# Up projection by seven block products for eight, with its sums on GpSimd and VectorE

### What does this kernel compute?

```python
def depthwise_conv_centred(x, w, b):
    k = w.shape[0]
    pad = k // 2
    s = x.shape[1]
    xp = jnp.pad(x, ((0, 0), (pad, pad), (0, 0)))
    out = xp[:, 0:s] * w[0]
    for j in range(1, k):
        out = out + xp[:, j:j + s] * w[j]
    return out + b
...
def conv_ffn(hn, w_up, conv_w, conv_b, w_down):
    u = depthwise_conv_centred(hn @ w_up, conv_w, conv_b)
    gate, val = jnp.split(u, 2, axis=-1)
    return (jax.nn.gelu(gate, approximate=True) * val) @ w_down
...
    for l in range(DEPTH_2):
        mixed = hybrid_mixer(rms_norm(x, mix_pre_g[l]), w_in[l], mlstm_conv_w[l], mlstm_conv_b[l],
                             mlstm_gate_b[l], mlstm_head_g[l], w_out[l])
        x = x + rms_norm(mixed, mix_post_g[l])
        ff = conv_ffn(rms_norm(x, ffn_pre_g[l]), w_up[l], ffn_conv_w[l], ffn_conv_b[l], w_down[l])
        x = x + rms_norm(ff, ffn_post_g[l])
```

### What does the change do?

Chunks 2 to 21 of each layer no longer take 16 products with 256 moving columns. Tokens (two halves of 128), features (pairs of blocks) and outputs (gate and value) are seen as 2 by 2 blocks, and each feature pair is done in seven products of 128x128x128 with 128 moving columns, 28 for a chunk, by Winograd's form. GpSimd makes the three sums of weight blocks that this needs and the one that is put back into the ring, 4 operations of 128x512 for each chunk, one or two chunks ahead of TensorE. VectorE makes the four sums of token blocks once for each layer. A chunk now fills two PSUM banks (`up` and `upb`); ScalarE copies the first product to SBUF, and VectorE adds the products up in four operations (`up_totals`) into a tile in SBUF (`u_out`). The taps of ScalarE and VectorE read that tile in place of the PSUM bank. The sums of `hid` blocks for the down projection move from GpSimd to VectorE (`chunk_sums`), and VectorE's loop runs two steps behind for the product into `hid`.

```diff
@@ -270,7 +270,7 @@
     u += [("PT", l, 1, j) for j in range(4)] + [("mo", l, 1), ("hT", l, 1), ("O", l, 1)]
     u += [("mix", l, t, j) for t in tiles for j in range(2)]
     u += [("nT", l, 1, 0, j) for j in range(2)] + [("up", l, 0), ("up", l, 1)] + [("nT", l, 1, 1, j) for j in range(2)]
-    u += [("up", l, c) for c in range(2, FC)]
+    u += [(name, l, c) for c in range(2, FC) for name in ("upb", "up")]
     u += [("sum", l, 1), ("down", l, 0, 0), ("down", l, 0, 1), ("sum", l, 7), ("down", l, 1, 0), ("sum", l, 5), ("sum", l, 6), ("down", l, 1, 1)]
     if l + 1 < LAYERS:
         u += [("nT", l + 1, 0, 0, j) for j in range(2)]
...
@@ -2087,7 +2088,11 @@
     t_sums = Arena(mem.work, mqk_at).take(2, 3, 512)
     totals = Arena(mem.work, mqk_at).take(5, 512)
     assert aqk_at + 4 * SEVENS * P <= hid_at and SEVENS % 4 == 0 and SEVENS * 2 == FC - FC % 4 - 4
-    assert hid_at + FC * L <= mqk_at
+    assert hid_at + FC * L + 512 <= mqk_at and aqk_at + 5120 <= hid_at
+    x_sums = Arena(mem.work, xn_at).take(4, KC // 2, P)
+    u_sums = [Arena(mem.work, at).take(4, P) for at in (aqk_at + 4096, aqk_at + 4608, hid_at + FC * L, ex_at + 1536, ex_at + 2048, ex_at + 2560)]
+    u_sums = [u_sums[0:3], u_sums[3:6]]
+    u_out = [hm.rearrange("p t h n -> p (t h) n"), mem.gain.rearrange("p (a b) -> p a b", b=P)]
     R = Arena(mem.route)
     gs = R.take(1, L)[:, 0]
     SM = Arena(mem.small)
...
@@ -2112,7 +2117,21 @@
     def bank(*name):
         return psum[:, B.no(name)]
 
-    kinds = ("mix", "down")
+    def up_of(l, c, part):
+
+        if c < 2:
+            return bank("up", l, c)[:, part * L:(part + 1) * L]
+        return u_out[c % 2].rearrange("p a b -> p (a b)")[:, P + 4 * P * part:P + 4 * P * part + L]
+
+    def rope_done(l, n):
+        return rope_ready, l * (2 * NT + FC - 2) + n
+
+    def up_sums_done(l, c):
+        return rope_done(l, 2 * NT + c - 1)
+
+    def taps_of(l, c, first=False):
+        return tap_ready, l * (2 * FC - 2) + (c + 1 if c < 2 else 2 * c - (1 if first else 0))
+
 
     def sync(sp):
         last = {}
...
@@ -2179,18 +2198,23 @@
                     step(pool.tensor_tensor(v[:, :, 0], rope_tmp[:, 0], rope_tmp[:, 1], ALU.subtract))
                     step(pool.tensor_tensor(v[:, :, 1], rope_tmp[:, 2], rope_tmp[:, 3], ALU.add))
                     pool.nop().then_inc(rope_ready, 1)
-            if l + 1 < LAYERS:
-                pool.wait_ge(gain_used, (2 * l + 1) * 2)
-                gain_rows(l + 1, 0)
-            for g in range(SEVENS // 4):
-                pool.wait_ge(hid_ready, l * FC + 8 * g + 8)
-                pairs = hid[:, 8 * g:8 * g + 8].rearrange("p (i k) t -> p i k t", k=2)
-                a11, a12, a21, a22 = (pairs[:, :, k, t * P:(t + 1) * P] for t in range(2) for k in range(2))
-                s1, s2, s3, s4 = (s_sums[:, i, 4 * g:4 * g + 4] for i in range(4))
+            for c in range(2, FC):
+                if c == 2:
+                    pool.wait_ge(*B.ready("O", l, 1))
+                elif c >= 4:
+                    pool.wait_ge(*B.ready("up", l, c - 2))
+                if c == 5 and l + 1 < LAYERS:
+                    pool.wait_ge(gain_used, (2 * l + 1) * 2)
+                    gain_rows(l + 1, 0)
+                if c % 2 == 0:
+                    pool.wait_ge(*S.ready("up", l, c // 2))
+                w = slot(S.no(("up", l, c // 2)), KC, 512).rearrange("p (i k) n -> p i k n", k=2)
+                a11, a12, a21, a22 = (w[:, :, k, 256 * part + P * (c % 2):256 * part + P * (c % 2) + P] for part in range(2) for k in range(2))
+                s1, s2, s4 = u_sums[c % 2]
                 step(pool.tensor_tensor(s1, a21, a22, ALU.add))
-                step(pool.tensor_tensor(s3, a11, a21, ALU.subtract))
+                step(pool.tensor_tensor(a21, a11, a21, ALU.subtract))
                 step(pool.tensor_tensor(s2, s1, a11, ALU.subtract))
-                pool.tensor_tensor(s4, a12, s2, ALU.subtract).then_inc(s_ready, 1)
+                pool.tensor_tensor(s4, a12, s2, ALU.subtract).then_inc(rope_ready, 1)
             if l + 1 < LAYERS:
                 pool.wait_ge(gain_used, (2 * l + 2) * 2)
                 gain_rows(l + 1, 1)
...
@@ -2394,6 +2418,36 @@
                 ins = matmul(pe, bank("up", l, c)[:, part * L + cols.start:part * L + cols.stop], w[:, k, c0:c0 + P], h[:, k, cols],
                              k == 0, k == KC - 1)
             return ins
+
+        def up_sevens(l, c, w):
+
+            a, b = ("up", l, c), ("upb", l, c)
+            s1, s2, s4 = u_sums[c % 2]
+            x1, x2, x3, x4 = (x_sums[:, n] for n in range(4))
+            gate, val = slice(P * (c % 2), P * (c % 2) + P), slice(256 + P * (c % 2), 256 + P * (c % 2) + P)
+
+            def product(name, n, lhsT, rhs, i, fresh=False):
+                return pe.matmul(bank(*name)[:, n * P:(n + 1) * P], lhsT, rhs, start=fresh and i == 0, stop=i == KC // 2 - 1,
+                                 skip_group_check=True)
+
+            pe.wait_ge(*up_sums_done(l, c))
+            if c == 2:
+                pe.wait_ge(s_ready, l * DOWN_SUMS + 1)
+            empty(*b)
+            empty(*a)
+            for i in range(KC // 2):
+                k, k1 = 2 * i, 2 * i + 1
+                last = i == KC // 2 - 1
+                product(b, 2, w[:, k, val], x3[:, i], i, True)
+                product(b, 1, s1[:, i], x1[:, i], i)
+                ins = product(b, 0, w[:, k1, val], x4[:, i], i)
+                if last:
+                    ins.then_inc(*B.fills(*b))
+                product(a, 1, s2[:, i], x2[:, i], i, True)
+                product(a, 3, s4[:, i], h[:, k1, P:], i)
+                product(a, 0, w[:, k, gate], h[:, k, 0:P], i)
+                ins = product(a, 2, w[:, k1, gate], h[:, k1, 0:P], i)
+            ins.then_inc(*B.fills(*a))
 
         def up(l):
             w = ready("up", l, 0)
...
@@ -2413,10 +2467,7 @@
             for c in range(2, FC):
                 if c % 2 == 0:
                     w = ready("up", l, c // 2)
-                empty("up", l, c)
-                for part in range(2):
-                    ins = up_part(l, c, part, slice(0, L), range(KC), w)
-                ins.then_inc(*B.fills("up", l, c))
+                up_sevens(l, c, w)
 
         def down(l):
 
...
@@ -2702,23 +2753,34 @@
 
             def tap(c):
 
-                act.wait_ge(*B.ready("up", l, c))
+                if c < 2:
+                    act.wait_ge(*B.ready("up", l, c))
+                else:
+                    act.wait_ge(*B.released("up", l, c))
+                    act.wait_ge(*B.released("upb", l, c))
                 if c >= 3:
                     act.wait_ge(hid_ready, l * FC + (c - 2))
                 for part in range(2):
                     f = c + FC * part
-                    ins = act.activation(taps[:, c % 3, part], bank("up", l, c)[:, part * L:(part + 1) * L], ACT.Identity,
+                    ins = act.activation(taps[:, c % 3, part], up_of(l, c, part), ACT.Identity,
                                          scale=prm(l, "ffn_w")[:, 3 * f + 1:3 * f + 2], bias=prm(l, "ffn_b")[:, f:f + 1])
                 ins.then_inc(tap_ready, 1)
+
+            def first_product(c):
+
+                act.wait_ge(*B.ready("up", l, c))
+                act.activation(u_out[c % 2][:, 7], bank("up", l, c)[:, 0:P], ACT.Copy).then_inc(tap_ready, 1)
 
             def gelu(c):
                 act.wait_ge(conv2_ready, l * FC + (c + 1))
                 act.activation(taps[:, c % 3, 0], taps[:, c % 3, 0], ACT.Gelu_apprx_tanh).then_inc(gelu_ready, 1)
 
             for c in range(FC):
+                if c >= 2:
+                    first_product(c)
+                    gelu(c - 2)
                 tap(c)
-                if c >= 1:
-                    gelu(c - 1)
+            gelu(FC - 2)
             gelu(FC - 1)
             load_root_table()
             take(totals[:, 1], bank("sum", l, 1), "sum", l, 1)
...
@@ -2939,20 +3001,51 @@
             post_norm(l, 0, 1)
             pre_norm(l, 1, 1)
             normed(l, 1, 1)
+            hp = h.rearrange("p (i k) t -> p i k t", k=2)
+            b11, b12, b21, b22 = (hp[:, :, k, t * P:(t + 1) * P] for k in range(2) for t in range(2))
+            x1, x2, x3, x4 = (x_sums[:, n] for n in range(4))
+            step(TT(x1, b12, b11, ALU.subtract))
+            step(TT(x3, b22, b12, ALU.subtract))
+            step(TT(x2, b22, x1, ALU.subtract))
+            TT(x4, b21, x2, ALU.subtract).then_inc(s_ready, 1)
 
             def outer_taps(c):
 
-                dve.wait_ge(tap_ready, l * FC + (c + 1))
+                dve.wait_ge(*taps_of(l, c))
                 for part in range(2):
                     f = c + FC * part
-                    u, v = bank("up", l, c)[:, part * L:(part + 1) * L], taps[:, c % 3, part]
+                    u, v = up_of(l, c, part), taps[:, c % 3, part]
                     fw = prm(l, "ffn_w")[:, 3 * f:3 * f + 3]
```

(45 more changed lines are left out.)

### Where does the old version spend its time?

One profiled execution on the slowest core, in us unless ns is written; L12 is line 12 of the kernel. 1 busy time (PEld: TensorE's weight loads), 2 busy tenths in 40 slices (PEclk: granted clock), 3 DMA queues, 4 the chain that ended last, 5 costly groups with the idle time before them and its releaser, 6 DMA issues.

```text
span 2043.2 us, 23068 instructions
## 1 busy us (share of the span) xinstructions
PE 1953.8 (96%) x9008; PEld 1117.3 (55%) x9008; DVE 652.7 (32%) x1324; ACT 411.7 (20%) x871; POOL 110.3 (5%) x183
## 2 busy tenths in 40 slices
PE   7999999999989899989899999999999999999998
PEld 3767875333333233333333333756888456768863
DVE  1487513222112122211212221543333445433353
ACT  2134213111111011111101112143221023421210
POOL 0000000000000000000000000110000011000000
PEclk9999999999999999999999999999999999999999
DMA  9855368999999999999999999153544434344440
GB/s 344 295 202 191 131 231 333 418 427 428 428 427 428 428 428 427 428 428 427 428 428 428 427 426 369 62 206 114 174 137 164 147 131 165 113 135 154 136 173 33
DMA packets 136421, 582.21 MB, mean 285 GB/s; under 512 B 9848, under 2 KB 56064, under 8 KB 110752
## 3 DMA queue, kind: packets, MB, share of 16 engines
q1 hardware_dynamic: 131808, 574.70, 70.7%
q0 software_dynamic: 4544, 6.57, 1.1%
HBM read 580.18 MB, written 2.63 MB: 285 GB/s over the span
## 4 chain that ended last, share of the span: by engine, by line
PE 75%; DMA 20%; DVE 3%; ACT 1%; issue 1%; SPq 0%; DVEq 0%; ACTq 0%
PE psum L358 51%; DMA ring<-w_gu 11%; PE psum L694 11%; PE psum L636 9%; DMA work<-w_gu 9%; PE psum L2213 1%; DVE work L1854 1%; PE psum L681 1%; PE psum L670 1%; PE psum L1078 1%; DMA ring<-w_ada 0%; PE psum L1120 0%; PE psum L1109 0%; SPq L461 0%; DVE work L1852 0%
## 5 line engine op out<-in xcount | busy, mean ns | idle before, releaser
L358 PE MATMUL psum<-normed,ring 128*128 128x256 f32 (+1 forms) x2400 | 497.1, 368 | 0.0
L358 PEld LDWEIGHTS psum<-normed,ring 128*128 128x128 f32 x2400 | 434.4, 190 | 58.3 <-issue 4.1
L636 PE MATMUL psum<-ring,normed 128*64 128x512 f32 x1024 | 236.3, 615 | 33.0 <-DMA ring<-w_gu 31.8
L636 PE MATMUL psum<-work,normed 128*64 128x512 f32 x1024 | 234.3, 612 | 29.3 <-DMA work<-w_gu 29.3
L358 PE MATMUL psum<-work 128*128 128x128 f32 (+7 forms) x1248 | 227.3, 352 | 1.9 <-ACT work L2554 1.7
L358 PEld LDWEIGHTS psum<-work 128*128 128x128 f32 (+2 forms) x1248 | 151.7, 185 | 87.3 <-issue 74.3
L358 PE MATMUL psum<-ring,work 128*128 128x512 f32 (+1 forms) x464 | 197.5, 578 | 0.1
L636 PEld LDWEIGHTS psum<-ring,normed 128*64 128x64 f32 x1024 | 76.0, 141 | 190.9 <-issue 164.3
L636 PEld LDWEIGHTS psum<-work,normed 128*64 128x64 f32 x1024 | 80.5, 141 | 181.1 <-issue 181.1
L358 PE MATMUL psum<-ring,normed 128*128 128x512 f32 (+1 forms) x368 | 152.3, 567 | 0.7 <-PE psum L358 0.4
L358 PEld LDWEIGHTS psum<-ring,work 128*128 128x128 f32 x464 | 87.4, 190 | 100.0 <-issue 98.7
(11 more groups left out here) (328 smaller groups left out, 1425.0 us busy)
## 6 DMA issues: line engine op xcount, KB each, us to landing
ring<-w_gu SPq DMA_DIRECT2D x64, 2048.0 KB, 27.3
work<-w_gu SPq DMA_DIRECT2D x62, 2048.0 KB, 27.3
work<-w_dn SPq DMA_DIRECT2D x32, 2048.0 KB, 27.2
ring<-w_dn SPq DMA_DIRECT2D x28, 2048.0 KB, 27.5
ring<-w_in SPq DMA_DIRECT2D x23, 2048.0 KB, 10.1
ring<-w_up SPq DMA_DIRECT2D x44, 1024.0 KB, 7.2
ring<-w_down SPq DMA_DIRECT2D x10, 2048.0 KB, 7.8
ring<-w_ada SPq DMA_DIRECT2D x8, 2048.0 KB, 9.0
```

What stands on the lines that cost most here:

```text
L358: return pe.matmul(out, lhsT, rhs, start=first, stop=last, **kw)
L636: ins = pe.matmul(b[r], self.hgT[:, 2 * q + k, r], ws[e][:, k, n0:n0 + 512], start=q == 0 and k == 0, stop=q == QUARTERS - 1 and k == 1, s ...
```

### How fast was the old version?

| | |
|---|---|
| median of 3 runs | 2045.03 us (2043.11 to 2045.64) |
| the profiled execution's own time | 2044.89 us |
| its span | 2043.2 us |
| TensorE products busy | 1953.8 us (96%) |
| VectorE busy | 652.7 us (32%) |
| ScalarE busy | 411.7 us (20%) |
| GpSimd busy | 110.3 us (5%) |
| share of TensorE's products (line 358) in the chain that ended last | 51% |

### What was expected?

TensorE bounds the changed stage and would save 26 us, but turns between VectorE and GpSimd make a chunk about 8 us, 18 to 40 us more over some 36 chunks; forecast 30 us more, 2075 us, range 2012 to 2105.

### What happened to the run time?

Slower: a run takes 0.99% more time than it did.

The kernel became slower: 2065.42 us median (2064.16 to 2065.88, 4 runs) against 2045.34 us before (2043.11 to 2045.71), ratio 1.0099 with a 95% interval of 1.0082 to 1.0117.

The account below looks back on a forecast made before the run.

Parts of the forecast that it names:

- the taking of turns: Up-projection chunks: VectorE operations with two SBUF inputs and GpSimd's sums exclude each other, 7.4 us a chunk; 6 chances in 10.
- The price of TensorE's products: Up projection: 0.223 us per 128-column product, 28 about 6.25 us; 0.66 us less for each of 40 chunks, 26 us.
- step from the turns to the time: Up-projection chunks: 7.4 us of turns, about 8 us with gaps and totals; over some 36 chunks 18 to 40 us more.
- half a sentence: Down projection: VectorE would be late there too; no time of its own given.
- The other side: Up-projection chunks: VectorE and GpSimd overlap freely, TensorE keeps 6.25 us a chunk, kernel near 2018 us; faster given 0.36.

### Why was the prediction right?

The forecast was 2075 us, range 2012 to 2105, slower with 0.60; the kernel took 2065.4 us, 20 us more than before.

**Main cause.** In this kernel VectorE's operations that read two SBUF tiles take turns with GpSimd's sums of weight blocks, which read SBUF too. The change put both into the same stage: the convolution's taps on VectorE now read their input from SBUF and no longer from PSUM, and GpSimd makes four sums of 1.27 us for each chunk. A tap goes from 0.48 us to 1.16 us in the mean, and VectorE's product of gate and value from 0.42 to 1.00 us. VectorE's loop takes 7.6 us a chunk, where the same operations take about 4.3 us with GpSimd's sums made tiny, and TensorE, which needs 6.25 us, ends up waiting for it. With the sums of GpSimd cut to 8 columns, and VectorE's operations left as they were, the kernel took 2020.2 us: the taking of turns costs 45 us, and the seven products without it would have won 25 us.

**The price of TensorE's products** was read rightly: 0.223 us for one with 128 columns, from the halves of the first two chunks, so 6.25 us for the 28 of a chunk; the trace after shows 6.25 to 6.26 us, and the kernel that is free of the turns gains 25 us where 26 were forecast.

**The taking of turns** was given 6 chances in 10; the trace before could not show it, since none of GpSimd's sums there ran beside a VectorE operation with two SBUF inputs. It is shown now in two ways: with GpSimd's sums made tiny the taps return to 0.48 us, and with the totals put back in PSUM, where a tap has one SBUF input, they return to 0.48 us beside full sums (2039.6 us, and 2027.0 us when the last three chunks also free their banks early). The Trainium skill, "SBUF — State Buffer", section "Who interferes with whom", says that such instructions contend, and this case agrees: 1.16 us for 0.48. The Trainium skill, "SBUF — State Buffer", section "Summary: rules for kernel authors", adds that the one that comes second blocks until the first has finished. The trace agrees on both sides: taps that start within a sum end some 0.3 us behind it, and the five sums of the first layer that started 0.12 to 0.23 us after a tap took 1.39 to 1.50 us for 1.27, while those taps kept 0.48 us. VectorE loses more because GpSimd's sums follow one another closely and are longer, so most of its taps come second.

**What was mis-sized: where the time would be lost.** The prediction's step from the turns to the time took about 8 us for a chunk over some 36 chunks against 6.91 us before, as if TensorE kept step with the turns. It did not: two banks of eight per chunk let it run ahead for 14 chunks (1448.84 to 1537.53 us) without a wait for VectorE, and chunks 2 to 21 of the first layer even took 5.2 us less than before (133.0 for 138.1 us). The bill came at the down projection, whose first products need banks and weight sums from the late VectorE: 11 us of waiting in the first layer, and 3 us more because TensorE's products ran at 1.2 GHz after each of its two pauses. The prediction named this only in half a sentence and gave it no time. Its 30 us stand against 20 us measured. That is near partly by luck: with the 7.6 us measured its sum would have given some 25 us, but the 20 us came by another path.

**The other side**, 2018 us if the engines overlap freely, was the right price for that case: 2020.2 us with the sums out of the way.

### What carries over to other kernels?

Before work is moved to GpSimd, list what VectorE does in the same stretch and how many of its inputs lie in SBUF: here two meant that an operation of 0.48 us waited for GpSimd's sums of 1.27 us and took up to about 1.5 us. Writing an intermediate back to its PSUM bank instead of to SBUF took that wait from the taps, with as many operations on VectorE (2039.6 us for the kernel, for 2065.4), but a bank held longer was a wait elsewhere (13 us here). An engine slower than the stage stayed hidden here as long as the banks lasted (14 chunks), so look for its debt at the next stage that needs it.

### What did the runs show of the hardware that was not expected?

The turns were very uneven, though each engine waited when it came second. A tap of 0.48 us that fell among GpSimd's close sums mostly cost GpSimd 0.06 us (1.27 to 1.33) and VectorE 0.9 us (0.48 to 1.38). A tap that began 0.15 us before a sum kept its 0.48 us, and the sum took 1.47 us. Of VectorE's sums of `hid` blocks, the first four in the first layer met GpSimd's sums: three of them took 1.64 to 1.65 us for 0.69, and the sums beside them 1.60 to 1.65 us for 1.27. After the pauses of 3.2 and 7.8 us at the down projection the granted clock stood at 0.50, and the first products of 512 columns after each pause took 0.93 us for 0.43 us: some 3 us in the first layer beside the 11 us of the waits themselves.
